# Folding the token axis of a Fourier branch, with the latent norms moved ahead of it

**Profiler page.** How to read it: one execution, slowest core, us unless ns; L and a number is a source line. 1 busy time by engine, 2 the same in 40 slices (tenths; PEclk the granted TensorE clock), 3 DMA queues, 4 the chain that set the end, 5 groups by cost and what they waited for, 6 DMA issues and landing times.

```text
span 1869.3 us, 24430 instructions
## 1 busy us (share of the span) xinstructions
PE 1806.7 (97%) x8634; PEld 1421.9 (76%) x8634; DVE 1185.8 (63%) x1708; ACT 378.1 (20%) x800; POOL 1224.8 (66%) x1189
## 2 busy tenths in 40 slices
PE   6999999999999999999999999999999899999997
PEld 3788888887875688878888888778545687888785
DVE  7888658874674411678833785799884987107613
ACT  2111000001214611121100001344786110001001
POOL 3476777675665366757767777948463948668761
PEclk8999999999999999999999999999899999999998
DMA  8555554542222022345525542523010222233221
GB/s 307 180 180 168 168 198 163 177 142 80 90 77 68 1 68 91 117 156 182 174 92 172 190 141 85 121 68 101 15 46 1 91 65 93 90 102 100 90 90 45
DMA packets 225033, 214.39 MB, mean 115 GB/s; under 512 B 22401, under 2 KB 220222, under 8 KB 224958
## 3 DMA queue, kind: packets, MB, share of 16 engines
q1 hardware_dynamic: 223904, 212.75, 35.4%
q10 hardware_dynamic: 1054, 0.66, 0.1%
HBM read 211.30 MB, written 2.10 MB: 114 GB/s over the span
## 4 chain that ended last, share of the span: by engine, by line
PE 82%; DVE 7%; POOL 4%; issue 3%; ACT 2%; DMA 1%; ACTq 0%; DVEq 0%; POOLq 0%; SPq 0%
PE ps L726 22%; PE ps L728 22%; PE ps L727 21%; POOL w_lo L660 3%; PE ps L749 2%; PE ps L1238 2%; DVE ada_sum L1780 2%; PE ps L1249 2%; PE ps L750 2%; PE ps L755 2%; PE ps L1269 2%; PE ps L1040 1%; PE ps L808 1%; PE ps L1061 1%; PE ps L1049 1%
## 5 line engine op out<-in xcount | busy, mean ns | idle before, releaser
L660 POOL TENSOR_TENSOR w_lo<-raw,w_hi 128x512 fp32r<-128x512 f32 (+2 forms) x588 | 775.4, 1348 | 12.1
L726 PE MATMUL ps<-h_hi,w_hi 128*128 128x512 f32 (+1 forms) x1248 | 490.2, 393 | 1.6 <-DVE h_lo L2269 1.4
L728 PE MATMUL ps<-h_hi,w_lo 128*128 128x512 f32 (+1 forms) x1248 | 487.0, 390 | 0.0
L727 PE MATMUL ps<-h_lo,w_hi 128*128 128x512 f32 (+1 forms) x1248 | 486.6, 390 | 0.0
L652 POOL TENSOR_TENSOR w_hi<-raw,ones 128x8 fp32r<-128x8 f32 x147 | 34.8, 236 | 505.8 <-PE ps L728 395.5
L1780 DVE SCALAR_TENSOR_TENSOR ada_sum<-ada,cT,ada_sum 128x256 f32<-128x256 f32 x378 | 325.8, 862 | 13.4
L726 PEld LDWEIGHTS ps<-h_hi,w_hi 128*128 128x128 f32 (+1 forms) x1248 | 234.7, 188 | 54.6 <-issue 4.6
L728 PEld LDWEIGHTS ps<-h_hi,w_lo 128*128 128x128 f32 (+1 forms) x1248 | 234.6, 188 | 49.9
L727 PEld LDWEIGHTS ps<-h_lo,w_hi 128*128 128x128 f32 (+1 forms) x1248 | 234.8, 188 | 48.5
L726 PE MATMUL ps<-g_hi,w_hi 128*128 128x512 f32 x608 | 237.9, 391 | 3.3 <-ACT sg L1698 3.1
L728 PE MATMUL ps<-g_hi,w_lo 128*128 128x512 f32 x608 | 236.7, 389 | 0.0
(11 more groups left out here) (361 smaller groups left out, 2371.3 us busy)
## 6 DMA issues: line engine op xcount, KB each, us to landing
ada<-in_ada_w SPq DMA_DIRECT2D x31, 1024.0 KB, 5.2
ada<-in_w_ada SPq DMA_DIRECT2D x24, 1024.0 KB, 6.9
raw<-in_ffn_w_gate SPq DMA_DIRECT2D x22, 1024.0 KB, 6.7
raw<-in_ffn_w_up SPq DMA_DIRECT2D x22, 1024.0 KB, 5.1
raw<-in_w_in SPq DMA_DIRECT2D x16, 1024.0 KB, 5.0
raw<-in_w_up SPq DMA_DIRECT2D x16, 1024.0 KB, 5.2
raw<-in_w_down SPq DMA_DIRECT2D x16, 1024.0 KB, 5.0
raw<-in_ffn_w_down SPq DMA_DIRECT2D x16, 768.0 KB, 4.4
```

Source lines behind the costliest of these rows:

```text
L660: last = pool.tensor_tensor(lo[:, c], src[:, c], hi[:, c].bitcast(F32), ALU.subtract)
L726: pe.matmul(o, wh, xh, start=start, stop=False)
L727: pe.matmul(o, wh, xl, start=False, stop=False)
L728: return pe.matmul(o, wl, xh, start=False, stop=stop)
```

**Starting point.**

- median of 3 runs: 1874.05 us (1867.88 to 1875.07)
- profiled execution, time and span: 1871.11 us, 1869.3 us
- granted TensorE clock, mean of the span: 0.979
- PE busy: 1806.7 us (97%)
- DVE, POOL, ACT busy: 1185.8, 1224.8, 378.1 us (63, 66, 20%)
- chain that ended last, by engine: PE 82%, DVE 7%, POOL 4%, issue 3%, ACT 2%

**Computes.**

```python
def rms_norm(x, g):
    x32 = x.astype(jnp.float32)
    y = x32 * lax.rsqrt(jnp.mean(x32 * x32, axis=-1, keepdims=True) + NORM_EPS)
    return (y * g.astype(jnp.float32)).astype(x.dtype)

def fourier_mix(u):                       # 512 tokens, 4 groups of 128
    b, s, _ = u.shape
    ug = u.reshape(b, s, FOURIER_GROUPS, FOURIER_GROUP_DIM).astype(jnp.float32)
    f = jnp.fft.fft2(ug, axes=(1, 3), norm="ortho").real
    return f.reshape(b, s, FOURIER_WIDTH).astype(u.dtype)

z = h @ w_in[l]
u_f, q_lat, kv_lat, k_rope, gate_logits = jnp.split(
    z, [SPLIT_1, SPLIT_2, SPLIT_3, SPLIT_4], axis=-1)
y_a = fourier_mix(u_f) @ w_fourier_out[l]
q = rms_norm(q_lat, q_norm) @ w_q_up      # 384 wide
kv = rms_norm(kv_lat, kv_norm) @ w_kv_up  # 256 wide
```

**Change tried.** The input of the transform is folded along the tokens: for token s from 1 to 255 the sum and the difference of tokens s and 512 - s are formed, and tokens 0 and 256 are kept as they are. The cosine table is then needed only against the sums and the sine table only against the differences, so both fit into one table of 512 rows; token 256 rides in the sine half's first row, through three extra multiplications per group. That table gets split halves of its own. The sums of the latent norms and the spreading of their inverses move between projection groups 7 and 9, on 128 columns (32 partitions by quarter of the tokens), and the latent chunks are placed between folds and evictions on VectorE and ScalarE.

```diff
-    dft_s = np.stack([np.cos(s) * norm, -np.sin(s) * norm]).astype(np.float32)
+    dft_s = np.concatenate([np.cos(s) * norm, -np.sin(s) * norm]).astype(np.float32)
+    dft_s[HT] = np.where(np.arange(T) % 2, -norm, norm)
...
+    upper_u = place("upper_u", [P, 2, HT], at=at(0))
+    dft_hi = place("dft_hi", [P, SLOT], F32R, at=at(2))
+    dft_lo = place("dft_lo", [P, SLOT], F32R, at=at(70))
...
+            elif n == W_DFT_S:
+                pool.wait_ge(tile_used, W_MIX + 1)
...
             for c0, m in outs:
+                if g == 8:
+                    for i, (b, s) in enumerate(((B_NORM, sq_sum), (B_NORM2, sq_sum2))):
+                        pe.wait_ge(l_acc, (3, 5)[i])
+                        quarter_sums(b, s, ones[:, 0:ROWS_Q], True, True).then_inc(l_sum, 1)
+                if g == 9:
+                    pe.wait_ge(l_inv, 1)
+                    spread(B_NORM, rb[:, 2 * P:3 * P])
+                    spread(B_NORM2, rb[:, 3 * P:4 * P]).then_inc(l_rb, 1)
...
-            pe.matmul(ps[:, b], ones[:], s[:], start=True, stop=True).then_inc(l_sum, 1)
...
-        for gr in range(4):
-            for sp2 in range(2):
-                pe.wait_ge(win_free, g - 3)
-                if sp2 == 0:
-                    pe.wait_ge(win_free, 7 + gr)
-                for c in range(2):
-                    s = slice(P * (2 * sp2 + c), P * (2 * sp2 + c) + P)
-                    last = mm3(ps[:, g % 4, 256 * c:256 * c + 256], u_hi[:, gr, s], u_lo[:, gr, s], ch, cl, True, True)
...
+        def along_d(gr):
+            pe.wait_ge(win_free, g + gr - 3)
+            pe.wait_ge(u_low, gr + 1)
+            b = (g + gr) % 4
+            for k in range(4):
+                c = slice(P * k, P * k + P)
+                d = slice(P * (k // 2), P * (k // 2) + P)
+                last = mm3(ps[:, b, c], u_hi[:, gr, c], u_lo[:, gr, c], ch[:, d], cl[:, d], True, True)
+                if k == 2:
+                    last = mm3(ps[0:1, b, c], u_hi[:, gr, HT:HT + 1], u_lo[:, gr, HT:HT + 1], ch[:, 0:P], cl[:, 0:P], True, True)
+            signal(last, win_mm, gr, 4)
+
+        def along_s(gr):
+            if gr == 0:
+                pe.wait_ge(split_done, W_DFT_S + 1)
+            pe.wait_ge(win_free, g + gr + 1)
+            for k in range(4):
+                c = slice(P * k, P * k + P)
+                last = mm3(ps[:, (g + 4 + gr) % 4], a_hi[:, gr, c], a_lo[:, gr, c], th[:, k], tl[:, k], k == 0, k == 3)
+            signal(last, win_mm, gr, 4)
...
+        for gr in range(3):
+            along_d(gr)
+        along_s(0)
+        along_d(3)
+        for gr in range(1, 4):
+            along_s(gr)
...
+        def fold_high(j):
             wait_product(act, win_mm, 6 + j, 2, W_MIX)
-            act.copy(u_hi[:, j], ps[:, (6 + j) % 4]).then_inc(win_hi, 1)
+            act.copy(upper_u[:, j % 2], ps[:, (6 + j) % 4, HT:T]).then_inc(u_half, 1)
+            act.wait_ge(u_folded, 2 * j + 2)
+            act.wait_ge(win_free, 7 + j)
+            act.copy(u_hi[:, j], tt[:, j % 2]).then_inc(win_hi, 1)
...
+        def fold(j):
+
+            f, u = tt[:, j % 2], ps[:, (6 + j) % 4]
+            dve.wait_ge(u_half, j + 1)
+            first, mirrored = u[:, 1:HT], upper_u[:, j % 2, HT - 1:0:-1]
+            dve.tensor_tensor(f[:, 1:HT], first, mirrored, ALU.add).then_inc(u_folded, 1)
+            dve.tensor_tensor(f[:, HT + 1:T], first, mirrored, ALU.subtract).then_inc(u_folded, 1)
+            dve.tensor_copy(f[:, 0:T:HT], u[:, 0:T:HT]).then_inc(win_free, 1)
...
+        fold(0)
+        fold(1)
+        dve.wait_ge(l_std, 2)
+        dve.reciprocal(rb[:, 2 * P:4 * P], std[:, 2 * P:4 * P]).then_inc(l_inv, 1)
+        fold(2)
+        dve.wait_ge(l_rb, 1)
+        latents(0, 1)
+        fold(3)
+        for j in range(3):
+            along_d_low(j)
+        latents(2, 3)
+        along_d_low(3)
+        along_s_low(0)
+        latents(4)
+        for j in range(1, 4):
+            along_s_low(j)
```

More of the change, by code:

```diff
@@ L28 @@
 NQ = T // P
+HT = T // 2
 D_FF = 2816
@@ L66 @@
 W_DFT_S = W_DFT_D + 1
-W_FO = W_DFT_S + 2
+W_FO = W_DFT_S + 1
 W_QUP = W_FO + 2
@@ L129, in constants @@
     dft_d = np.concatenate([np.cos(d), np.sin(d)], 1).astype(np.float32)
-    s = 2 * np.pi * (np.outer(np.arange(T), np.arange(T)) % T) / T
+    s = 2 * np.pi * (np.outer(np.arange(HT), np.arange(T)) % T) / T
     norm = (T * P) ** -0.5
-    dft_s = np.stack([np.cos(s) * norm, -np.sin(s) * norm]).astype(np.float32)
+    dft_s = np.concatenate([np.cos(s) * norm, -np.sin(s) * norm]).astype(np.float32)
+    dft_s[HT] = np.where(np.arange(T) % 2, -norm, norm)
     return k, dft_d, dft_s
@@ L201, in build @@
     u_lo = place("u_lo", [P, 4, T], F32R, at=at(54))
-    a_hi = place("a_hi", [P, NQ, 4, 256], F32R, at=at(62))
-    a_lo_0 = place("a_lo_0", [P, 2, 4, 256], F32R, at=at(78))
-    a_lo_1 = place("a_lo_1", [P, 2, 4, 256], F32R, at=at(0))
+    a_hi = place("a_hi", [P, 4, T], F32R, at=at(62))
+    a_lo = place("a_lo", [P, 4, T], F32R, at=at(78))
+    upper_u = place("upper_u", [P, 2, HT], at=at(0))
+    dft_hi = place("dft_hi", [P, SLOT], F32R, at=at(2))
+    dft_lo = place("dft_lo", [P, SLOT], F32R, at=at(70))
     k_all = place("k_all", [QK, MLA_HEADS, T], at=at(46))
@@ L291, in build @@
     n_sq, n_acc, n_sum, n_std, n_inv, n_rb = (sem(f"norm_{s}") for s in ("sq", "acc", "sum", "std", "inv", "rb"))
-    l_sq, l_acc, l_sum, l_std, l_rb = (sem(f"lat_{s}") for s in ("sq", "acc", "sum", "std", "rb"))
+    l_sq, l_acc, l_sum, l_std, l_inv, l_rb = (sem(f"lat_{s}") for s in ("sq", "acc", "sum", "std", "inv", "rb"))
     h_t, h_hi_done, h_lo_done = sem("h_t"), sem("h_hi_done"), sem("h_lo_done")
@@ L300, in build @@
     win_mm, win_hi, win_free = sem("win_mm"), sem("win_hi"), sem("win_free")
+    u_half, u_folded, u_low = sem("u_half"), sem("u_folded"), sem("u_low")
     ang, sin_done = sem("ang"), sem("sin_done")
@@ L359, in tile_plan @@
             t[W_MIX + j] = whole(w_in[:, :, c0:c0 + n])
+        t[W_DFT_S] = whole(a["dft_s"].rearrange("(k p) m -> p k m", p=P))
         t[W_DFT_D] = whole(a["dft_d"].rearrange("(k p) m -> p k m", p=P))
         for j in range(2):
-            t[W_DFT_S + j] = whole(a["dft_s"][j].rearrange("(k p) m -> p k m", p=P))
             t[W_FO + j] = whole(w2d(a["w_fourier_out"])[:, :, 512 * j:512 * j + 512])
@@ L414, in split_room @@
             return third_hi, third_lo
+        if n == W_DFT_S:
+            return dft_hi, dft_lo
         if n in W_NAT:
@@ L946, in _ @@
                 g += 1
-        for i, (b, s) in enumerate(((B_NORM, sq_sum), (B_NORM2, sq_sum2))):
-            pe.wait_ge(l_acc, (3, 5)[i])
-            pe.matmul(ps[:, b], ones[:], s[:], start=True, stop=True).then_inc(l_sum, 1)
         n = W_DFT_D
@@ L954, in _ @@
         ch, cl = slot(w_hi, n, 1, 256)[:, 0], slot(w_lo, n, 1, 256)[:, 0]
-        for gr in range(4):
-            for sp2 in range(2):
-                pe.wait_ge(win_free, g - 3)
-                if sp2 == 0:
-                    pe.wait_ge(win_free, 7 + gr)
-                for c in range(2):
-                    s = slice(P * (2 * sp2 + c), P * (2 * sp2 + c) + P)
-                    last = mm3(ps[:, g % 4, 256 * c:256 * c + 256], u_hi[:, gr, s], u_lo[:, gr, s], ch, cl, True, True)
-                signal(last, win_mm, g - 10, 8)
-                g += 1
@@ L965, in _ @@
[L965 to L978, removed]
@@ L979, in _ @@
-        g += 4
+        def along_d(gr):
[9 more added lines that the diff above has]
+            signal(last, win_mm, gr, 4)
@@ new lines, in along_s @@
+        def along_s(gr):
[6 more added lines that the diff above has]
+            signal(last, win_mm, gr, 4)
+        th, tl = slot(w_hi, W_DFT_S, 4, T), slot(w_lo, W_DFT_S, 4, T)
+        for gr in range(3):
+            along_d(gr)
@@ L980, in _ @@
+        along_s(0)
+        along_d(3)
+        for gr in range(1, 4):
+            along_s(gr)
+        g += 8
         for j in range(2):
@@ L987, in _ @@
                     if j == 0 and first == 0 and k >= 2:
-                        pe.wait_ge(win_free, 19 + k)
+                        pe.wait_ge(win_free, 15 + k)
                     for m in (first, first + 1):
@@ L994, in _ @@
                 g += 2
-        pe.wait_ge(win_free, 30)
+        pe.wait_ge(win_free, 26)
         pe.wait_ge(l_lo_done, 5)
@@ L1019, in _ @@
         pe.wait_ge(split_done, n + 1)
-        pe.wait_ge(l_std, 2)
         for h in range(MLA_HEADS):
@@ L1476, in _ @@
             act.activation(sq[:, j % 2], lat[:, j], ACT.Square).then_inc(l_sq, 1)
-        for j in range(4):
+        def fold_high(j):
             wait_product(act, win_mm, 6 + j, 2, W_MIX)
-            act.copy(u_hi[:, j], ps[:, (6 + j) % 4]).then_inc(win_hi, 1)
[L1480 to L1484, removed]
@@ L1485, in _, with along_d_high @@
-        for i, (b, dst, n) in enumerate(((B_NORM, std, Q_RANK), (B_NORM2, rb, KV_RANK))):
+            act.copy(upper_u[:, j % 2], ps[:, (6 + j) % 4, HT:T]).then_inc(u_half, 1)
```

(62 more changed lines are left out.)

**After the run.** Faster: a run takes 0.56% less time than it did.

The changed kernel takes 1861.68 us (median of 6 runs, 1859.02 to 1862.91) against 1872.74 us before (median of 6, 1867.88 to 1875.07): ratio 0.9944, 95% interval 0.9933 to 0.9955, that is 8.4 to 12.5 us less. The two profiled executions span 1859.9 and 1869.3 us, 9.4 us apart. The predicted range, 1859.5 to 1870.5 us around 1866, held it; it is faster by 0.56%, and the interval reaches to both sides of half a per cent.

A forecast was written before the change was run, and what follows sets the result against it. TensorE at full granted clock was taken to pace the changed stretch, 29.4 us before; after, 1.0 + 1.7 + 7.1 + 10.9 = 20.7 us plus about 1 us of waits saves about 7.7, giving 1866 us, between 1859.5 and 1870.5.

The forecast's parts named there:

- The step that had no weight in the prediction: After the stretch from last input projection to output projection: nothing seen there would take back the saving of about 7.7 us.
- The product along the tokens: On TensorE: 48 instead of 96 multiplications of 512 columns, costing 10.9 us instead of 21.7.
- Spreading the inverse norms: Latent norms on TensorE: spreading the inverse back costs eight plain multiplications of 128 columns, 1.7 us.
- the sums at 1 us: Sums of the latent norms on TensorE: they shrink from 1.7 us to about 1.
- the 7.7 us predicted: Last input projection to output projection: 29.4 us before, 20.7 plus about 1 us of new waits after.
- The product along d: On TensorE: 60 multiplications of 128 columns instead of 48 of 256, 7.1 us against 5.8 plus a short table wait.
- new waits: TensorE in the changed stretch: about 1 us added, likeliest from the split of the output weights.
- the split of the output weights: Likeliest new wait: about 9 us whole, startable only when the product along d frees its slot, some 8 us before needed.
- The way to the other side: GpSimd's splits stretch VectorE's parts from 0.69 to 1.74 us, each fold's handovers hold TensorE: 1877 us.

**Why the prediction was right.**

**The main cause.** TensorE paces this stretch, and the fold takes 48 of the 96 multiplications of 512 columns along the tokens away. That is the whole gain: with them put back into the changed kernel, and all else left as changed, it took 1873.07 us, 1.0001 (0.9991 to 1.0010) of the time before, against 1861.68 us for the change. In the trace those 48 cost 10.9 us. The change's own stretch is shorter by about 10 us: before, 29.4 us from the norm sums to the output projection; after, 0.6 + 1.7 us for sums and spread and 17.1 us from the product along d to the output projection, 19.4 us. The two profiled executions differ by only 9.4 us, since the changed one came to the same multiplication of the input projection, ahead of everything that was changed, 0.6 us later (447.35 instead of 446.74 us).

**The step that had no weight in the prediction.** It said that nothing behind the halved product would take the gain back. In the changed kernel that is right, but only because the rest of the change makes it so. With the product halved in the kernel before and nothing moved, the time rose to 1876.22 us (1.0025 of before, 1.0015 to 1.0035): TensorE stood 10.6 us waiting for evictions that VectorE held behind the latent chunks. With the chunks put together again in the changed kernel TensorE waited 5.2 us, and with the table's own room taken away 3.3 us; each ran once and took 1869.0 us. With the full product put back, these arrangements together gained nothing; each keeps TensorE from a wait that the shorter product opens.

**Terms of the sum.** The product along the tokens was predicted at 10.9 us and took 11.1 (2.84 + 8.27). Spreading the inverse norms was put at 1.7 us and took 1.7, the sums at 1 us and took 0.6. Beside these 0.4 us two terms were too dear, so the 7.7 us predicted fell short of the 9.4 us between the two profiled executions and of the measured 11.1 us (8.4 to 12.5):

- The product along d was put at 7.1 us for 60 multiplications of 128 columns and took 6.0. The pace was read from a product elsewhere in the kernel with 66 stationary columns, 0.118 us. Here 48 multiplications with 128 stationary columns stand 0.112 us apart, and the twelve extra ones for token 256, with a single stationary column, only 0.06 us. I had counted those as full ones; they make up most of the difference (some 0.7 us).
- About 1 us of new waits did not come. I named the split of the output weights, at some 9 us from the time that the product along d frees its slot. It took 7.8 us (502.92 to 510.74) beside a VectorE that was less in its way. TensorE's first load of these weights waited 0.16 us for it, and the multiplication behind that load did not wait. So the mechanism is there, with nothing to spare: by these times a still shorter product along the tokens would be held up by GpSimd, which no run tried.

Some of the distance from 1866 to 1861.68 us is the base: the forecast starts from 1874.05 us, the median of the three runs then on record, and six runs have 1872.74. The forecast held a gain within half a per cent likelier (0.59) than one over it (0.37). The measured 0.56% lies over it, but its interval, 0.45 to 0.67%, does not settle which of the two it is.

**The way to the other side.** The prediction gave slower by 0.5% a chance of 0.04, by VectorE holding TensorE while GpSimd's splits stretch its parts. The run with the halved product alone shows this stretching, though at the latent chunks, since that kernel has no folds: subtractions of 1.75 instead of 0.68 us and a time 0.25% above the one before. In the change little of it is left and none reaches TensorE, since two pairs of chunks stand at 489.4 to 493.0 and 499.7 to 502.5 us, mostly while GpSimd has nothing to split (491.8 to 502.9 us). A second reason is easily missed: the change leaves the spread inverses in PSUM, where TensorE writes its products, and VectorE's multiplication of a chunk with an inverse from there took 0.70 us beside a split, where the one with the inverse in SBUF took 1.66 us in the run with the halved product alone.

**What the price of a wait left out.** Before the runs I priced a wait on TensorE at its own length. After the waits of 3.3, 5.2 and 10.6 us the granted clock was at its lower level, and ten to thirteen multiplications ran some 0.43 us apart instead of 0.23: 2.2 to 2.6 us on top. That makes the waits which the change avoids dearer, and by that the order of VectorE's work matters more than its busy share (63%) says.

**What to carry to other kernels.**

When a product on the bottleneck engine is cut, follow the engines that must deliver around it at the new, earlier times: here half of the product left out and nothing moved lost 4.7 us, and the fold with the norms, the latent chunks and the table moved gained 11. Put the side work of VectorE where GpSimd is idle, so that it ends before the evictions that TensorE needs next, and let it read one operand from PSUM where it can. Price a wait of TensorE of several microseconds with the slow multiplications that follow it.

**What the runs showed of the hardware.**

- In these products the stationary operand matters more than the moved columns: 128 moved columns cost 0.112 us with 128 stationary columns and 0.060 us with one, while 256 moved columns with 128 stationary ones cost 0.120 us. It is not only the number of stationary columns: with 66 of them, in another product of the kernel, 128 moved columns cost 0.118 us. The Trainium skill, "TensorE: Matmul & The Clock Gate", section "LDWEIGHTS (loading the stationary operand)", says that the load's time goes by the columns of the stationary operand and gives columns / 1.2 in ns. For 128 columns that is an estimate of 107 ns, near the 112 ns of the trace; for 66 it is an estimate of 55 ns, and there the measured 118 ns differ, and decide. What paces that product stays open.
- The granted clock fell to 0.50, the lower of its two levels (1.2 of 2.4 GHz), with TensorE's wait of 10.6 us in this stretch, and with waits of 3.3 and 5.2 us to 0.56 to 0.59 as the mean of 4 us; behind the 0.2 us wait of the kernel before, it stayed at 1.00. The length of the wait does not decide alone: behind a wait of 1.7 us further on it fell in the run without the table's own room (0.83 over 10 us) and stayed at 1.00 in the kernels before and after.
- Beside GpSimd's splits a VectorE subtraction with both operands in SBUF took 1.75 us instead of 0.68, while one with an operand in PSUM kept to 0.62 us (2.47 us for four) beside a split. The Trainium skill, "SBUF — State Buffer", section "SBUF: two separate sides", tells of a port pair that a VectorE instruction with two SBUF inputs and a GpSimd instruction that reads SBUF lock against each other for the whole instruction. The trace agrees on which instructions are held up and which are not (1.75 against 0.62 us); the lock itself it does not show.
